# Streaming-encoder kernel on eight cores: transfers moved from SyncE to ScalarE, one buffer added, two orders of TensorE work changed

### Which function is being tuned?

```python
def conv_pool_mixer(h, ...):          # layer 0
    z = h @ w_in                      # value, gate (512 each), u (512)
    a = a_val * sigmoid(a_gate)
    a = causal_depthwise_conv(a, width=31) + dw_b
    a = silu(layernorm(a, ln_g, ln_b))
    # u: four groups of 128 channels, trailing mean over 2/4/8/16 frames
    # minus the frame itself, a 128x128 map per group, a scale
    return concatenate([a, p]) @ w_out

def hgrn2_mixer(h, ...):              # layer 1, 8 heads, 128x128 state each
    q, f_raw, i, g = split(h @ w_in, 4)
    f = lb + (1 - lb) * sigmoid(f_raw); k = 1 - f
    S = f * S + k (outer) i           # per frame, done in chunks
    o = q @ S
    return (rmsnorm_per_head(o) * gn_g * silu(g)) @ w_out

# x + mixer(rmsnorm(x)); x + (silu(h @ w1) * (h @ w3)) @ w2; both layers
```

### What was edited?

- The convolution matrices of a pass that follows a full pass, and the last two of a pass that follows a state pass, are loaded by transfers that ScalarE issues, no longer SyncE. They signal semaphores of their own.
- The result of the second block of the pass before is stored by a transfer that ScalarE issues after the last sigmoid of the input projections; SyncE issued it ahead of the rearranging transfers of both blocks. SyncE's load of the next input of that block comes behind the rearranging transfers of the second block, no longer between the two blocks.
- The second block's convolved values go into `tmp`, no longer into `cv`, and VectorE's evacuation no longer waits for the first block's Silu.
- In the first layer's output projection, first block, the sums of squares of output tiles 0 to 5 are no longer issued one by one from tile 2 on, but in pairs at tiles 5, 6 and 7.
- In the recurrence of a state pass the transposes of the keys of heads `u - 2` come ahead of the value projections of `u`, no longer behind them.

```diff
--- before.py
+++ after.py
@@ -229,6 +229,7 @@
             cw_part = lambda e: cwa[:, 2 + e] if e < 3 else cwb[:, e - 3] if e < 6 else cwa[:, e - 6]
             cw_built = lambda m: 8 if m == 0 else 4 if after_full(m) else 0
             conv_w = lambda e: cw_part(e).rearrange("p (j d m) -> p j d m", j=2, d=9)
+            cv_of = lambda s: tmp if s else cv
             kT_of = lambda m, h: (kT if full[m] else kTs)[:, h % 2]
             two = lambda m, buf: buf[:, 0:2 * N[m]].rearrange("p (s n) -> p s n", s=2)
             pair2 = lambda m, b: ps[:, b:b + 2, 0:N[m]]
@@ -281,7 +282,8 @@
             u_cp = sem("u_cp")
             d_mk = sem("d_mk")
             cw_out = sem("cw_out")
-            cw_in = [sem("cw_in%d" % g) for g in range(4)]
+            cw_in = [sem("cw_in%d" % g) for g in range(3)]
+            cw_in_act = [None, None, sem("cw_in_act2"), sem("cw_in_act3")]
             a4_in = [sem("a4_in%d" % s) for s in range(2)]
             ct_in = [sem("ct_in%d" % s) for s in range(2)]
             cv_mm = sem("cv_mm")
@@ -453,7 +455,7 @@
                     w.wait_ge(a4_in[s], m)
                     for j in range(4):
                         if j % 2 == 0:
-                            w.wait_ge(*((d_mk, m, 2 * g + j // 2) if 2 * g < cw_built(m) else (cw_in[g], m)))
+                            w.wait_ge(*((d_mk, m, 2 * g + j // 2) if 2 * g < cw_built(m) else (cw_in_act[g] if g == 3 or after_full(m) else cw_in[g], m)))
                         for d in range(9):
                             ins = pe.matmul(ps[:, g, j * tq:(j + 1) * tq], conv_w(2 * g + j // 2)[:, j % 2, d, :], src[:, g, j, HQ - d:HQ - d + tq],
                                             start=d == 0, stop=d == 8, skip_group_check=True)
@@ -512,7 +514,10 @@
                             banks.free_at(b, (res, m, "mix", l, mo, s))
                             if l == 0 and s == 0 and mo >= 4:
                                 pool_map(m, mo - 4, 1, 6 + mo % 2)
-                            if mo >= 2:
+                            if l == 0 and s == 0:
+                                for c in range(2 * mo - 10, 2 * mo - 8) if mo >= 5 else ():
+                                    norm_sum((m, "ffn", l, s), c, 4)
+                            elif mo >= 2:
                                 norm_sum((m, "ffn", l, s), mo - 2, 4 + s)
                             if (s, mo) == (1, 0):
                                 norm_sum((m, "ffn", l, 0), 6, 4)
@@ -651,8 +656,8 @@
                             heads(f, m, u, 0, 1)
                             if u == 3:
                                 norm_sums(m + 1, "mix", 0, 0)
+                            transposes(m, u - 2)
                             heads(i, m, u, 0, 1)
-                            transposes(m, u - 2)
                             heads(increments, m, u - 2, 0, 1)
                         norm_sums(m + 1, "mix", 0, 1)
                         return
@@ -755,6 +760,18 @@
                             if p == 3:
                                 heads(copies_kT, m - 1, 3, 0, 1)
 
+                        if after_full(m) and p == 0:
+                            w.wait_ge(cw_out, 7)
+                            w.wait_ge(n_hn, m, "mix", 0, 1, 7)
+                            conv_weights_in(m, 4)
+                        if after_state(m) and p == 3:
+                            w.wait_ge(cw_out, 7)
+                            conv_weights_in(m, 6)
+                    if after_full(m):
+                        w.wait_ge(n_hn, m - 1, "fin", 0, 1, 7)
+                        t0 = t0_of[m - 1] - t0_of[first_full] + N[m - 1]
+                        act.dma_start(out=yT[:, :, t0:t0 + N[m - 1]], in_=hT[:, :, cols(m - 1, 1)]).then_inc(y_out[1].h, y_out[1].mark(m - 1, by=16))
+
                     def pooled(q, s):
                         w.wait_ge(g_mm, m, "u", q, s)
                         act.copy(u32[:, q, hcols(m, s)], ps[:, banks.of["u", m, q, s], 0:n]).then_inc(u_cp.h, u_cp.mark(m, q, s))
@@ -775,8 +792,12 @@
                         pool_copy(m, g, 0)
                     ln_rstd(m, 1)
 
+                def conv_weights_in(m, first):
+                    for e in range(first, 8):
+                        act.dma_start(out=cw_part(e), in_=cw_d[e]).then_inc(cw_in_act[e // 2].h, cw_in_act[e // 2].mark(m, by=16))
+
                 def convolved(m, g, s):
-                    src = cv[:, g, 0:N[m]]
+                    src = cv_of(s)[:, g, 0:N[m]]
                     w.wait_ge(cv_ev, m, g, s)
                     if s:
                         w.wait_ge(ln_mm, m, g, 0)
@@ -796,7 +817,7 @@
                     w.wait_ge(ln_t, m, s, g, 1)
                     for j in range(4):
                         i = 4 * g + j
-                        ins = act.activation(dst[:, g, j, :], cv[:, g, j * tq:(j + 1) * tq], AF.Silu, bias=LNB[:, i:i + 1], scale=LNG[:, i:i + 1])
+                        ins = act.activation(dst[:, g, j, :], cv_of(s)[:, g, j * tq:(j + 1) * tq], AF.Silu, bias=LNB[:, i:i + 1], scale=LNG[:, i:i + 1])
                     ins.then_inc(ca_a.h, ca_a.mark(m, s, g))
 
                 def pool_copy(m, g, s):
@@ -1115,10 +1136,8 @@
                 def convolved(m, g, s):
                     tq = TQ[m]
                     w.wait_ge(cv_mm, m, g, s)
-                    if s:
-                        w.wait_ge(ca_a, m, 0, g)
                     four = lambda ap: ap.rearrange("p (j t) -> p j t", j=4)
-                    dve.tensor_tensor(four(cv[:, g, 0:N[m]]), four(ps[:, banks.of["conv", m, g, s], 0:N[m]]), DWB[:, 4 * g:4 * g + 4].unsqueeze(2).to_broadcast([128, 4, tq]), ALU.add).then_inc(cv_ev.h, cv_ev.mark(m, g, s))
+                    dve.tensor_tensor(four(cv_of(s)[:, g, 0:N[m]]), four(ps[:, banks.of["conv", m, g, s], 0:N[m]]), DWB[:, 4 * g:4 * g + 4].unsqueeze(2).to_broadcast([128, 4, tq]), ALU.add).then_inc(cv_ev.h, cv_ev.mark(m, g, s))
 
                 def ln_statistics(m, s):
                     tq, b = TQ[m], banks.of["ln", m, s]
@@ -1131,7 +1150,7 @@
 
                 def ln_chunk(m, s, g):
                     tq = TQ[m]
-                    c = cv[:, g, 0:N[m]].rearrange("p (j t) -> p j t", j=4)
+                    c = cv_of(s)[:, g, 0:N[m]].rearrange("p (j t) -> p j t", j=4)
                     w.wait_ge(ln_ac, m, s, "rs")
                     dve.tensor_tensor(c, c, mu[:, s, 0:tq].unsqueeze(1).to_broadcast([128, 4, tq]), ALU.subtract).then_inc(ln_t.h, ln_t.mark(m, s, g, 0))
                     w.wait_ge(ln_t, m, s, g, 0)
@@ -1438,10 +1457,11 @@
                     t0 = t0_of[m] - t0_of[first_full] + s * N[m]
                     sp.dma_start(out=yT[:, :, t0:t0 + N[m]], in_=hT[:, :, cols(m, s)]).then_inc(y_out[s].h, y_out[s].mark(m, by=16))
 
-                def conv_weights_in(m, es, *ready):
+                def conv_weights_in(m):
+
                     w.wait_ge(cw_out, 7)
-                    w.wait_ge(*ready)
-                    for e in es:
+                    w.wait_ge(h_mm, m - 1, "f", 1, 0)
+                    for e in range(6):
                         sp.dma_start(out=cw_part(e), in_=cw_d[e]).then_inc(cw_in[e // 2].h, cw_in[e // 2].mark(m, by=16))
 
                 def by_phases(m, s):
@@ -1465,29 +1485,22 @@
                 sp.dma_start(out=inv.rearrange("p a b -> p (a b)"), in_=inv_d).then_inc(c_in.h, c_in.mark("par", by=16))
                 load_x(0, 1, hT, x_h)
                 for m in range(NP):
-                    if after_state(m):
-                        conv_weights_in(m, range(6, 8), h_tr, m - 1, 7)
-                    if after_full(m):
-                        w.wait_ge(n_hn, m, "mix", 0, 1, 7)
-                        conv_weights_in(m, range(cw_built(m), 8), g_mm, m, "gate", 0, 0)
-                    if after_full(m):
-                        store_y(m - 1, 1)
                     by_phases(m, 0)
-                    if after_full(m):
-                        w.wait_ge(y_out[1], m - 1)
-                        load_x(m, 1, hT, x_h)
                     if m == 0:
                         for e in range(8):
                             w.wait_ge(d_mk, m, e)
                             sp.dma_start(out=cw_d[e], in_=cw_part(e)).then_inc(cw_out.h, cw_out.mark(e, by=16))
                     by_phases(m, 1)
+                    if after_full(m):
+                        w.wait_ge(y_out[1], m - 1)
+                        load_x(m, 1, hT, x_h)
                     by_channels(m, 0)
                     by_channels(m, 1)
                     if not full[m]:
                         for s in range(2):
                             w.wait_ge(n_hn, m, "mix", 1, s, 7)
                             load_x(m + 1, s, hT, x_h)
-                        conv_weights_in(m + 1, range(6), h_mm, m, "f", 1, 0)
+                        conv_weights_in(m + 1)
                         continue
                     if m + 1 < NP:
                         w.wait_ge(o_mm, m, "mix", 1, 7, 1)
```

### What does the profiler show before the change?

How to read it: one execution, slowest core, us unless ns; L and a number is a source line. 1 busy time by engine, 2 the same in 40 slices (tenths; PEclk the granted TensorE clock), 3 DMA queues, 4 the chain that set the end, 5 groups by cost and what they waited for, 6 DMA issues and landing times.

```text
span 2293.6 us, 41500 instructions; the slowest of 8 cores (2270.9 to 2293.6 us)
## 1 busy us (share of the span) xinstructions
PE 2056.5 (90%) x15304; PEld 1314.1 (57%) x15304; DVE 887.7 (39%) x1591; ACT 882.9 (38%) x1520; POOL 316.0 (14%) x604
## 2 busy tenths in 40 slices
PE   2989999898999998889999879989899858988896
PEld 0444444655444446545555656767667647877785
DVE  3662111545512126462213553216632444236422
ACT  2362111655411128371113753119722344249421
POOL 1101101100120011102111102112121102122120
PEclk9999999999999999999999989999999989999998
DMA  6536605723473275437427347656394766676584
GB/s 136 151 63 99 100 7 100 191 43 83 64 127 54 39 161 108 86 62 125 73 50 198 54 86 129 109 106 97 58 191 76 153 148 113 129 139 104 89 156 88
DMA packets 123596, 237.61 MB, mean 104 GB/s; under 512 B 16256, under 2 KB 38912, under 8 KB 123392
## 3 DMA queue, kind: packets, MB, share of 16 engines
q0 software_dynamic: 85920, 181.20, 47.7%
q1 hardware_dynamic: 37472, 53.66, 7.1%
HBM read 397.80 MB, written 9.44 MB: 178 GB/s over the span
## 4 chain that ended last, share of the span: by engine, by line
PE 67%; ACT 10%; DVE 9%; issue 6%; DMA 5%; SPq 3%; DVEq 0%; ACTq 0%; POOLq 0%
PE ps L381 62%; DMA w<-ffn_w 3%; DVE hn L1009 2%; SPq L1453 2%; PE ps L368 1%; DVE hT L1022 1%; ACT cs L799 1%; PE ps L458 1%; SPq L1461 1%; DMA inv_sb<-invcnt 1%; DMA a<-a_st 1%; ACT L714 1%; DVE tA L1105 1%; DVE hT L1009 1%; ACT L859 1%
## 5 line engine op out<-in xcount | busy, mean ns | idle before, releaser
L381 PE MATMUL ps<-hn,w 128*128 128x256 bf16 (+3 forms) x6464 | 1066.0, 325 | 42.4 <-DVE hn L1009 21.7
L381 PEld LDWEIGHTS ps<-hn,w 128*128 128x128 bf16 x6464 | 634.4, 99 | 456.9 <-issue 84.6
L381 PE MATMUL ps<-h,w 128*128 128x512 bf16 (+3 forms) x2464 | 400.8, 322 | 16.5 <-DMA w<-ffn_w 16.0
L1163 DVE TENSOR_TENSOR h<-ps,tmp 128x512 bf16<-128x512 f32 (+3 forms) x308 | 169.0, 549 | 577.2 <-PE ps L381 558.8
L827 ACT ACTIVATE tmp<-ps 128x512 f32<-128x512 f32 (+3 forms) x308 | 148.7, 484 | 591.0 <-PE ps L381 588.0
L1365 POOL DMA_DIRECT2D w<-ffn_w x364 | 192.4, 529 | 1328.9 <-PE ps L381 1311.3
L381 PEld LDWEIGHTS ps<-h,w 128*128 128x128 bf16 x2464 | 240.1, 98 | 169.4 <-issue 19.8
L706 ACT ACTIVATE sqr<-hT 128x512 bf16<-128x512 f32 (+3 forms) x288 | 145.1, 529 | 466.3 <-DVE hT L1022 460.1
L1022 DVE TENSOR_TENSOR hT<-hT,ps 128x512 f32<-128x512 f32 (+3 forms) x224 | 120.9, 544 | 395.4 <-PE ps L381 395.2
L368 PE MATMUL ps<-sqr,onesb 128*128 128x512 bf16 (+3 forms) x288 | 85.4, 348 | 68.8 <-ACT sqr L706 67.8
L1009 DVE SCALAR_TENSOR_TENSOR hn<-hT,par_sb,rstd 128x512 bf16<-128x512 f32 (+3 forms) x208 | 118.4, 629 | 46.5 <-ACT rstd L716 46.5
(11 more groups left out here) (149 smaller groups left out, 1526.6 us busy)
## 6 DMA issues: line engine op xcount, KB each, us to landing
w<-ffn_w POOLq DMA_DIRECT2D x308, 256.0 KB, 5.8
w<-ffn_w POOLq DMA_DIRECT2D x56, 704.0 KB, 8.5
w<-hg_w_in POOLq DMA_DIRECT2D x112, 256.0 KB, 9.6
w<-cp_w_in POOLq DMA_DIRECT2D x60, 256.0 KB, 9.1
w<-cp_w_out POOLq DMA_DIRECT2D x40, 256.0 KB, 7.6
cwa<-conv_w SPq DMA_DIRECT2D x17, 576.0 KB, 9.9
hT<-xT SPq DMA_DIRECT2D x4, 2048.0 KB, 17.7
cwb<-conv_w SPq DMA_DIRECT2D x11, 576.0 KB, 17.2
```

What stands on the lines that cost most here:

```text
L381: ins = pe.matmul(out, lhs(k), rhs(k), start=first and i == 0, stop=last and i == len(ks) - 1)
L1163: dve.tensor_tensor(h1[:, j, cols(m, s)], ps[:, banks.of["up_b", m, l, j, s], 0:n], tmp[:, i % 4, 0:n], ALU.mult).then_inc(f_h1.h, f_h1.ma ...
```

### What were the times without the change?

| | |
|---|---|
| time, median of 3 runs | 2292.96 us (2289.16 to 2307.51) |
| time of the profiled execution | 2295.12 us |
| its span (core 1, the slowest) | 2293.6 us |
| spans of the odd cores 1, 3, 5, 7 | 2293.6, 2285.2, 2290.6, 2286.2 us |
| spans of the even cores 0, 2, 4, 6 | 2274.1, 2270.9, 2272.2, 2271.5 us |
| granted clock, odd / even cores | 0.963 to 0.967 / 0.977 to 0.981 |
| TensorE busy (core 1) | 2056.5 us, 90% |
| VectorE, ScalarE, GpSimd busy | 39%, 38%, 14% |

### What did the forecast say?

TensorE, busy 90% of the span, was taken as the bound, with only odd-core waits to win: 5 + 2 + 6 + 5 = 18 us, less some 2 us for ScalarE's issuing, gives 16 us: 2277 us, range 2262 to 2292 us.

### What happened to the run time?

Faster: a run takes 1.0% less time than it did.

The changed kernel takes 2270.75 us (2268.89 to 2271.18, 4 runs) against 2296.0 us of the kernel before, run beside it; the ratio is 0.9897, with a 95% interval of 0.9877 to 0.9916. The change makes the kernel 1.0% faster. In some executions, of the kernel before and of every experiment, the cores of one die or of both show a lower granted clock and the time is longer (up to 2623 us); all comparisons leave these out.

A forecast was written before the change was run, and what follows sets the result against it.

The forecast's parts named there:

- 5 us for the deferred sums: First squares of the output projection: TensorE waited 1.6 us there; deferring the sums takes about 1 us in each of five passes.
- 2 us for two matrix loads: Three other waits for rearranging transfers, 11.9 us together, lose two matrix loads ahead in SyncE's queue: 3 us at most.
- 6 us for the transposes: State recurrences: the new order no longer needs the banks that the values still hold; 6 of 7.3 us gained.
- The odd cores set the end: Whole span: waits can be won only on the odd cores, ending at 2285 to 2294 us against 2271 to 2274 us.
- The store behind the rearranging issues: Start of last pass: sixteen issues take about 10.2 us, not 16.3 us; 6 us earlier, contention gives back about 1.
- Transposing sooner doesn't move the copies of the keys: State recurrences: the copy starts when ScalarE is through with gates and logarithms, so 13.7 us of waits stay.
- The 7.3 us for the values: Waits on the values, from banks they still hold and the new order no longer needs; 6 us taken as gain.
- Only waits can be won: Whole span: TensorE is busy 90% of it, so only its waits can be won.
- The second buffer, nothing: Second block's convolution buffer: gives about 0, since ScalarE's order is unchanged.
- 2 us for ScalarE's issuing: Cost of ScalarE issuing the moved transfers: some 2 us, taken off the 18 us sum of gains.
- the slower case (2303 us): ScalarE's transfers hold back its sigmoids and the late store crowds second-half transfers: 10 us plus unrealised gains; over 1% slower 0.04.

### Why was the prediction nearly right, and what its sum lacked?

The kernel became 1.03% faster (2296.0 to 2270.75 us); 16 us or 0.7% had been forecast, 2277 us, within a range of 2262 to 2292 us. Two parts of the change carry the gain, and alone they measured nearly the same: the transposes ahead of the value projections 0.52% (about 12 us of time), the transfers moved to ScalarE 0.50% (about 11.5 us). The transfers shorten TensorE's waits (25.7 to 12.3 us on one odd core with the transfers alone moved); of what the transposes gain about half is waiting and half is matrix multiplications that run at a higher granted clock. The deferred sums of squares gave nothing (0.12% slower, interval -0.01 to 0.25%) and the second buffer 0.17% (0.01 to 0.33%). That the sum came as near as it did is in part luck: its 5 us for the deferred sums did not come, while two other terms, 2 us for two matrix loads and 6 us for the transposes, measured 6.9 and 12.7 us on the odd cores. Which side of 1% the kernel lands on is not settled (interval 0.84 to 1.23%).

- **The odd cores set the end, so only they count.** Right as the kernel stood: they were the longer ones by 11 to 23 us. Moving the matrix loads behind state passes alone, and filling idle time in the state recurrences, each changed the even cores by less than 1.5 us and still shortened the kernel by 0.3%. Left out was that the even cores, at 2271 to 2274 us, would next have set the end (an estimate from their spans): the kernel could come to 2270.75 us because the moved transfers, which alone made the even cores 9.3 us shorter, brought them to 2262 to 2265 us.

- **The store behind the rearranging issues, 6 us in the last pass, about 1 of it given back to contention.** Right in size, not in its picture. On core 1 it is 15.3 us from the first issue to the convolution where it was 21.4 us, and TensorE's wait there fell from 13.8 to 7.6 us; on the other three odd cores that wait fell by 1.9 to 4.4 us. The prediction took the sixteen issues to be slow one by one, 16.3 us against 10.2 us. In fact the first alone took 6.21 us on core 1 (1.9 to 5.0 us on the other three), and the rest 0.67 us each, before and after; with the transfers moved the first takes 0.6 us. While that first issue stood, the store and matrix loads of 2.3 MB, which SyncE had issued ahead of it, had not all landed (the loads by 1848.2 us, the store at 1856.6 us). What held it is not shown, and the store was never moved without the four loads, so their shares are not separated. Nor does the store go behind these issues now: ScalarE issued it 1.8 us after the first of them.

- **The two matrix loads ahead of the rearranging transfers in the passes that follow a state pass, taken at 2 us.** Under-sized. With these loads alone issued by ScalarE the kernel was 0.32% faster and the odd cores 6.9 us shorter. The reason was not the loads' own time in the queue. SyncE issues in order, and its wait for the last transposes of the recurrence stood ahead of the rearranging transfers, which had their data earlier: in the second pass these were there at 508.1 us, the loads could only go at 511.2 us, and the transfers followed at 512.2 us, 4.1 us late. With the loads on ScalarE they start within 0.2 us of their data. With all the change's transfers moved, and nothing else, TensorE's waits for them in the three passes went from 2.2, 3.5 and 6.1 us to 0, 1.4 and 4.5 us. The Trainium skill, "Trainium Kernel Development and Optimization", section "Key Constraints", says that issuing from several engines only saves the issuing sequencer's time. In this trace the larger saving was a semaphore wait at the head of the queue: two loads take 0.8 us to issue, and 4.1 us of delay went with them.

- **Transposing sooner doesn't move the copies of the keys, so the 13.7 us stay.** Half right. At the first pair of heads of a pass it holds: from the end of the gate projections to the first increments it is 11.88 us before and 11.87 us after, because ScalarE copies the keys when it is through with gates and logarithms. A reader of the waits alone would be misled, since the row of the keys falls from 13.7 to 4.0 us: 6.3 us of it only moved to the value projections, which now wait for a bank that ScalarE must empty. At the second pair ScalarE was free, there the copy did wait for the transposes, and 0.86 us a pass went.

- **The 7.3 us for the values go, of which 6 are gained.** Right in the cause: at the increments they are gone to zero. Together with the keys, these waits fell from 21.0 to 10.3 us, 10.7 us where 6 had been forecast.

- **Only waits can be won, so the sum counted waits alone.** This is the step that failed, by the largest amount. With the transposes alone moved, the three state recurrences were 13.2 us shorter on one odd core, but TensorE's idle time in them fell by only 6.3 us; the same matrix multiplications took 6.9 us less; over the whole spans of the four odd cores it is 12.4 us, of which 5.7 us are idle time. After the wait of 3.7 us and the 1.3 us behind it the granted clock fell to its lower level of 1.2 GHz for part of the next stretch (0.72 in the ten microseconds around it), and 32 projections that take 7.07 us at 2.4 GHz took 9.62 us, the slowest of such places (7.97 us and more in the others of the first two state passes). That this is a cost of its own was shown by adding work: 16 useless matrix multiplications in that idle time, with nothing starting sooner, brought those projections to 7.07 us in every one of these places, the odd cores' spans down by 7.4 us and the time down by 0.33%. The Trainium skill's "TensorE: Matmul & The Clock Gate", section "Part 1: The HAM clock gate (the "warmup" mystery)", says that the throttled state is the default and "activity releases the throttle"; these runs agree, with 0.72 against 1.00 in the same ten microseconds.

- **The deferred sums, 5 us.** Wrong. In the second pass's output projection TensorE's waits for squares fell from 2.8 to 0.8 us, but the pooling maps, for which it had not waited there, took 3.3 us. With the sums alone deferred, waits for squares fell by 6.6 us over the span and waits at the maps came to 15.0 us. As these waits read, VectorE and ScalarE set the pace of that stretch, and TensorE merely arrives at the next thing it lacks.

- **The second buffer, nothing.** Nearly: 0.17% faster with an interval that just leaves zero out. The odd cores were 4.1 us shorter, about what would come if VectorE, no longer held by the first block's Silu, fed the pooling maps sooner; the waits looked at, those of the third state pass's first layer, did not change by more than 0.1 us, so the cause is open.

- **2 us for ScalarE's issuing, and the slower case (2303 us) in which its transfers hold back the sigmoids and the late store crowds the second half.** The cost was not measured by itself; two loads take 0.8 us to issue in such a pass. The slower case did not come: the transfers alone made the kernel 0.50% faster.

### What carries over to other kernels?

Here a wait in an issuing engine's program held back every transfer behind it, so look first for transfers whose data were ready while an earlier one stood for a semaphore, and move the one that waits. A row of waits that shrinks may only have been split between two rows: measure from a fixed event ahead of the wait to the instruction that needed it. And price an idle stretch of TensorE together with the slower work behind it; where it can't be closed, compare the durations of the same group of matrix multiplications behind it.

### What did the runs show that was not expected?

Sixteen useless matrix multiplications, 3.6 us in each of three state passes, made the whole kernel 0.33% faster (0.17 to 0.48%), against 0.52% for the order of the transposes. And the first of sixteen small rearranging issues took 6.21 us, with a 1.28 MB store and matrix loads of 2.3 MB still under way from the same engine's queue, while the fifteen behind it took 0.67 us each: a mean over the sixteen (1.02 us) hides this.
